# Dense U products from a float32r pair, and six resident PSUM banks for the dense V sums of layer 0

## The chip, the cores and the metric

The program runs as one kernel on one core of a Trainium2 chip. The metric is the device time of one execution in microseconds (us). PE is TensorE, DVE is VectorE, ACT is ScalarE, POOL is GpSimd and SP is the engine that issues most DMAs. The three timed runs of the kernel before gave 5172.91, 5163.15 and 5174.36 us, a median of 5172.91 us.

## The reference, cut to what matters

Two layers run over 768 tokens in layer 0 (256 of context, 512 of the latent stream) and over 512 in layer 1. Each layer ends in a PEER mixer: every token picks, for each of 8 heads, 16 of 16384 experts and sums over them.

```python
q = (hb @ wq).reshape(n, PEER_HEADS, 2, PEER_HALF)
s = jnp.einsum('thpk,hpnk->thpn', q, keys)          # scores against 2 x 128 keys
s1, i1 = lax.top_k(s[:, :, 0], 16); s2, i2 = lax.top_k(s[:, :, 1], 16)
cand = s1[..., :, None] + s2[..., None, :]          # 256 candidates, the best 16 kept
eidx, gw = ..., softmax(sc)                         # expert = i1 * 128 + i2
a = jnp.einsum('thkd,td->thk', u_tab[eidx], hb)     # row of U times the token
w = gelu(a) * gw
return jnp.einsum('thk,thkd->td', w, v_tab[eidx])   # weighted rows of V
```

The tables U and V are 16384 x 1024 float32 for each layer, 64 MiB each. Everything is float32.

## The kernel before, in words

A token tile has 128 tokens. Each layer treats its token tiles in two ways. Some are **dense**: the products with all 16384 rows of U are made on TensorE, GELU is applied to all of them, and in the second stage they are multiplied by a table of gates that is zero where an expert was not picked. The others are **fetched**: the 128 expert rows of each token are gathered by indirect DMA, and VectorE makes the products. `DENSE_TILES = (3, 2)`: layer 0 has 3 dense and 3 fetched tiles (ND = 384 dense tokens), layer 1 has 2 and 2 (ND = 256). The mixer has two large stages in each layer.

**Activation stage** (`stage_peer_activate`). A loop over 128 key rows i, which are called tiles here too: each is 128 rows of U by 1024 columns (512 KB), loaded by SP into a ring of three (`u_raw`). TensorE transposes it in two halves of four 128x128 blocks (`turn`, L1556) into one PSUM bank each, ScalarE copies each bank to `u_t` (`turned_out`, L1624), and TensorE multiplies it by `h_dense` (`products`, L1565, eight products of ND columns in float32). A float32 product is two matmul records in the trace. `h_dense` is made once by VectorE as `h_hi + h_lo` (L1829), two float32r parts that the stage is given. ScalarE applies GELU (L1631) and SP stores the result, 512*ND bytes. The order on TensorE in iteration i is: turn(i+1, half 0), products(i, half 0), gates, turn(i+1, half 1), products(i, half 1).

Beside it runs the fetched part. POOL issues one indirect DMA for each of 128*NG expert rows (L1539, 512 KB each, NG the number of fetched tiles) into a ring of eight. VectorE takes them in order, one fused product and sum of 128x1024 each (L1842), against the token tile that TensorE has turned into PSUM (`turn_h`, L1576 and L1577). Between its rows VectorE also does the top-k routing of the next token tiles, and one-hot columns for the gate table (`one_hots`, L1825). A **quad** is four dense tokens of the gate table: VectorE makes one operand (L1825), ScalarE the other (`first_hots`, L1660 four times and L1664), TensorE multiplies them (`gates`, L1598, eight records), and ScalarE copies the bank out (`keep`, L1648).

The class `Turns` plans in which iteration each of these **events** comes, from fixed costs (7.37 us for a tile in layer 0, 5.33 us in layer 1). Its events, counted from that code: in layer 0 `turn_h(1)` stands in tile 67 and `turn_h(2)` in tile 105, with 23 quads before the first, 37 between the two (five tiles have two quads), 28 in the tiles after it, and 8 more behind the last tile. In layer 1 `turn_h(1)` stands in tile 82, with 24 quads before it and 40 after it, one in a tile. Each engine runs its own list strictly in order: if VectorE is late, TensorE waits at the event, and the other way round.

**Mix stage** (`stage_peer_mix`). SP loads 128 rows of V (512 KB each, a ring of eight), the activations of each (192 KB in layer 0, 128 KB in layer 1) and, for every 16 of them, the gates (3 MB or 2 MB). VectorE multiplies activations by gates (`multiply`, L1980), TensorE multiplies by V (L1942). POOL fetches the expert rows of V (L1924, a ring of sixteen), and VectorE adds each, times its weight, to one of two sums of 128x1024 in PSUM banks 4 to 7 (`weighted_row`, L2004). SP may load the next group of four V rows when TensorE is done with an older group (`y_done`).

The dense sums need ND*8 columns in PSUM. In layer 1 these are 2048 columns, four banks, and stay there for the whole stage (`RESIDENT`). In layer 0 they are 3072 columns, more than four banks, so TensorE sums a group of four V rows in one bank at a time, and VectorE adds each bank to `x_t` (`add`, L1988, 256 times), after which TensorE may use it again (`y_added`).

## Time and profile before

| | |
|---|---|
| median of three timed runs | 5172.91 us |
| the profiled execution | 5142.85 us (span 5141.0 us) |
| PE busy | 4198.6 us, 82% of the span |
| PE weight loads busy | 3188.4 us, 62% |
| DVE busy | 3266.5 us, 64% |
| ACT busy | 1323.8 us, 26% |
| POOL busy | 1419.4 us, 28% |
| DMA | 1254.78 MB, mean 244 GB/s |

The profiled execution is one run; every duration below comes from it. Busy time of PE is the time in which at least one matmul is under way. A merged row of a timeline gives the start, the time until the last of its instructions ends, and their number. "DMA share" is the mean busy share of the 16 DMA engines. The activation stage of layer 0 runs from about 1136 to 2085 us of the span, its mix stage from there to about 2951 us; in layer 1 they run from about 3792 to 4487 us and from there to about 5105 us.

### The profile page before, as it was taken

What the parts mean: (1) busy time and instruction counts of PE and PEld (TensorE: products, weight loads), DVE (VectorE), ACT (ScalarE), POOL (GpSimd) and SP (SyncE); (2) the same over time, 40 slices, a digit from 0 to 9 for tenths busy, and PEclk for the clock granted to TensorE, in tenths of its full rate; (3) what the DMA queues carried; (4) which work ended last, traced back from release to release, by engine and by line L of the source; (5) the groups of instructions that cost most, each with busy time, mean ns of one, the idle gap of its engine ahead of it and who ended that gap; (6) DMA issues with size and microseconds to landing.
All of it is one profiled execution on the core that took longest, in us unless ns stands there. A gap on an engine that the chain in (4) does not pass through costs nothing. (4 is left out here: it accounts for less than half of the span.)

```text
span 5141.0 us, 59219 instructions
## 1 busy us (share of the span) xinstructions
PE 4198.6 (82%) x21780; PEld 3188.4 (62%) x21780; DVE 3266.5 (64%) x6621; ACT 1323.8 (26%) x2531; POOL 1419.4 (28%) x1387
## 2 busy tenths in 40 slices
PE   6977688779999998587888777756789998777786
PEld 5864687676666666344544463534678887666675
DVE  3145774319997778577887823493349967555565
ACT  2125222213444655000000021421223565400000
POOL 0000331003332445344444300060004334344341
PEclk8989898889999999698999887957889999988997
DMA  4120101237987999999999710133249999899995
GB/s 165 58 76 31 40 5 33 90 116 290 320 330 266 402 404 414 361 391 384 390 392 389 294 32 19 18 103 82 66 153 375 336 347 414 335 405 402 403 403 232
DMA packets 469170, 1254.78 MB, mean 244 GB/s; under 512 B 52094, under 2 KB 191092, under 8 KB 463252
## 3 DMA queue, kind: packets, MB, share of 16 engines
q0 software_dynamic: 184320, 671.17, 33.9%
q1 hardware_dynamic: 277944, 570.82, 30.4%
q10 hardware_dynamic: 6620, 9.01, 0.5%
q8 instruction: 175, 2.87, 0.2%
q14 instruction: 111, 0.91, 0.0%
HBM read 1147.59 MB, written 103.25 MB: 243 GB/s over the span
## 5 line engine op out<-in xcount | busy, mean ns | idle before, releaser
L1942 PE MATMUL banks<-acts_in,v_rows 128*128 128x384 f32 (+1 forms) x4096 | 1164.1, 447 | 300.7 <-DMA v_rows<-peer_v 173.2
L1942 PEld LDWEIGHTS banks<-acts_in,v_rows 128*128 128x128 f32 x4096 | 799.4, 197 | 665.1 <-DMA v_rows<-peer_v 193.9
L1565 PE MATMUL banks<-h_dense,u_t 128*128 128x384 f32 (+1 forms) x4096 | 1200.0, 437 | 0.0
L1539 POOL DMA_INDIRECT rows<-peer_u,expert x640 | 633.1, 989 | 1619.2 <-DVE weight L1842 805.8
L1565 PEld LDWEIGHTS banks<-h_dense,u_t 128*128 128x128 f32 x4096 | 748.3, 193 | 246.0 <-issue 2.4
L1842 DVE CUSTOM_DVE_ANT_0 rows<-rows,banks 128x1024 f32<-128x1024 f32 x640 | 765.4, 1211 | 194.1 <-DMA rows<-peer_u,expert 129.6
L1924 POOL DMA_INDIRECT v_fetched<-peer_v,expert x640 | 606.8, 948 | 861.1 <-DVE banks L2004 746.7
L2004 DVE SCALAR_TENSOR_TENSOR banks<-v_fetched,weight,banks 128x1024 f32<-128x1024 f32 x630 | 784.1, 1281 | 0.0
L1980 DVE TENSOR_TENSOR acts_in<-acts_in,gates 128x384 f32<-128x384 f32 (+1 forms) x256 | 124.8, 488 | 430.8 <-DMA acts_in<-activations 430.6
L1933 ACT COPY y_tok<-banks 128x1024 f32<-128x1024 f32 x5 | 5.1, 1012 | 1461.4 <-DVE banks L2004 1461.4
L1624 ACT COPY u_t<-banks 128x512 f32<-128x512 f32 x512 | 299.9, 586 | 289.2 <-PE banks L1556 286.4
L1556 PE MATMUL banks<-ident,u_raw 128*128 128x128 f32 x2048 | 314.7, 277 | 61.2 <-DMA u_raw<-peer_u 60.8
L1556 PEld LDWEIGHTS banks<-ident,u_raw 128*128 128x128 f32 x2048 | 252.6, 143 | 146.8 <-DMA u_raw<-peer_u 78.5
L1598 PEld LDWEIGHTS banks<-gate_hot,first_hot 128*128 128x128 f32 x1280 | 172.9, 199 | 59.9 <-issue 37.0
L1660 ACT ACTIVATE first_hot<-iota,slots 128x128 f32<-128x128 f32 x640 | 204.6, 397 | 0.0
L1598 PE MATMUL banks<-gate_hot,first_hot 128*128 128x128 f32 x1280 | 176.5, 284 | 32.4 <-ACT first_hot L1664 13.4
L1825 DVE TENSOR_SCALAR gate_hot<-iota,slots 128x128 f32<-128x128 f32 x640 | 190.7, 363 | 16.7 <-PE banks L1598 16.5
L1017 POOL TENSOR_TENSOR z<-expo,keep_k 128x384 f32<-128x384 f32 x28 | 30.8, 1106 | 600.0 <-ACT expo L993 600.0
L1648 ACT COPY part<-banks 128x512 f32<-128x512 f32 x160 | 93.7, 585 | 343.3 <-PE banks L1598 343.1
L1988 DVE SCALAR_TENSOR_TENSOR x_t<-banks,mod,x_t 128x384 f32<-128x384 f32 (+1 forms) x264 | 159.6, 607 | 15.8 <-DMA x_t<-x_kept 15.8
L1631 ACT ACTIVATE acts<-banks 128x384 f32<-128x384 f32 (+1 forms) x256 | 110.3, 431 | 165.5 <-PE banks L1565 161.6
L478 PE MATMUL banks<-h_hi,peer_wq_hi 128*128 128x512 f32 (+1 forms) x384 | 118.5, 363 | 26.1 <-DVE peer_wq_lo L509 22.1
(444 smaller groups left out, 5688.6 us busy)
## 6 DMA issues: line engine op xcount, KB each, us to landing
u_raw<-peer_u SPq DMA_DIRECT2D x256, 512.0 KB, 7.9
v_rows<-peer_v SPq DMA_DIRECT2D x256, 512.0 KB, 15.2
gate_table<-part SPq DMA_DIRECT2D x20, 2048.0 KB, 11.7
activations<-acts SPq DMA_DIRECT2D x128, 192.0 KB, 5.8
gates<-gate_table SPq DMA_DIRECT2D x8, 3072.0 KB, 22.8
acts_in<-activations SPq DMA_DIRECT2D x128, 192.0 KB, 12.2
peer_wq_in<-peer_wq SPq DMA_DIRECT2D x16, 1024.0 KB, 5.3
ada_ring<-ada_w SPq DMA_DIRECT2D x32, 512.0 KB, 4.1
```

What stands on the lines that cost most here:

```text
L1539: pool.indirect_dma_start(out=ring[:, s % U_RING, :], out_offset=None, in_=rows_of_u, in_offset=bass.IndirectOffsetOnAxis(ap=expert[:, t, ...
L1556: last = nc.tensor.transpose(ps[:, TURN + c:TURN + c + P], u_raw[:, i % U_ROWS, c:c + P], g.ident[:])
L1565: last = nc.tensor.matmul(out, u_t[:, i % 2, k * P:(k + 1) * P], h[:, k], start=(k == 0), stop=(k == DK - 1))
L1598: last = nc.tensor.matmul(out[:, j * P:(j + 1) * P], first_hot[:, q % HOTS, j], gate_hot[:, q % HOTS, j], start=True, stop=True)
L1624: nc.scalar.copy(u_t[:, i % 2, c:c + BANK], ps[:, TURN + c:TURN + c + BANK]).then_inc(ut_ready, 1)
L1660: last = nc.scalar.activation(first_hot[:, b, j], iota[:], ACT.Abs, bias=slots[:, 0, c + j:c + j + 1])
L1825: last = nc.vector.tensor_scalar(gate_hot[:, b, j], iota[:], slots[:, 1, c + j:c + j + 1], slots[:, 2, c + j:c + j + 1], ALU.is_equal, ALU ...
L1842: nc.vector.tensor_tensor_reduce(out=row, in0=row, in1=ps[:, H:H + D], scale=1.0, scalar=0.0, op0=ALU.mult, op1=ALU.add, accum_out=weight[ ...
L1924: pool.indirect_dma_start(out=ring[:, s % V_RING, :], out_offset=None, in_=rows_of_v, in_offset=bass.IndirectOffsetOnAxis(ap=expert[:, t, ...
L1942: return nc.tensor.matmul(y_at(m if RESIDENT else j // GROUP * DK + m), v[:, j % V_ROWS, m * P:(m + 1) * P], acts[:, j % V_ROWS], start=st ...
L1988: nc.vector.scalar_tensor_tensor(out=x, in0=y_at(u), scalar=g.mod[:, layer, 40 + m, stream:stream + 1], in1=x, op0=ALU.mult, op1=ALU.add). ...
L2004: last = nc.vector.scalar_tensor_tensor(out=acc(k % 2), in0=row, scalar=weight[:, t, k:k + 1], in1=acc(k % 2), op0=ALU.mult, op1=ALU.add)
```

## The change

It has two parts, one in each stage.

In the activation stage, in both layers, `h_dense` goes. Each transposed half of U is copied to `u_hi` in float32r by ScalarE (`keep_hi`). TensorE then adds minus `u_hi` onto the transposed half in PSUM (`rest`, one product of 512 columns with a negative identity), and ScalarE copies what is left to `u_lo` (`keep_lo`). The products become three float32r ones: `u_hi` with `hi` and with `lo`, `u_lo` with `hi`. The transposes stay as they are but open one accumulation for the bank. The order on both engines changes as the diff shows. `Turns` isn't changed.

In the mix stage of layer 0 the dense sums stay in six PSUM banks for the whole stage, and the two sums of the fetched rows move from PSUM to SBUF (`row_sums`). A piece of 384 columns that crosses the border of a bank is made as two matmuls, so a V row has twelve products (four of 384 columns, four of 256, four of 128) where it had eight of 384. `add` is done once for each of the eight pieces at the end. Layer 1 keeps its layout; it gets one more wait of TensorE ahead of the last transposes.

```diff
-        h = a.sb("h_dense", [P, DK, ND])
         u_raw = a.sb("u_raw", [P, U_ROWS, D])
-        u_t = a.sb("u_t", [P, 2, D])
+        minus_r = a.sb("minus_ident_r", [P, P], F32R)
+        u_hi = a.sb("u_hi", [P, 2, D], F32R)
+        u_lo = a.sb("u_lo", [P, 2, D], F32R)
...
-                    pe.wait_ge(ut_ready, 2 * i + half - 1)
+                    pe.wait_ge(lo_ready, 2 * i + half - 1)
                 for k in range(HALF):
                     c = (half * HALF + k) * P
-                    last = nc.tensor.transpose(ps[:, TURN + c:TURN + c + P], u_raw[:, i % U_ROWS, c:c + P], g.ident[:])
+                    last = nc.tensor.matmul(ps[:, TURN + c:TURN + c + P], u_raw[:, i % U_ROWS, c:c + P], g.ident[:],
+                                            start=(k == 0), stop=False, is_transpose=True, skip_group_check=True)
                 last.then_inc(turned, 1)

-            def products(i, half):
-                pe.wait_ge(ut_ready, 2 * i + half + 1)
+            def rest(i, half):
+                pe.wait_ge(hi_ready, 2 * i + half + 1)
+                c = half * HALF * P
+                nc.tensor.matmul(ps[:, TURN + c:TURN + c + BANK], minus_r[:], u_hi[:, i % 2, c:c + BANK],
+                                 start=False, stop=True, skip_group_check=True).then_inc(rest_ready, 1)
+
+            def acts_at(i):
+                return ps[:, ACTS + i % 2 * BANK:ACTS + i % 2 * BANK + ND]
+
+            def products_hi(i, half):
+                pe.wait_ge(hi_ready, 2 * i + half + 1)
                 if half == 0 and i >= 2:
                     pe.wait_ge(gelued, i - 1)
-                out = ps[:, ACTS + i % 2 * BANK:ACTS + i % 2 * BANK + ND]
                 for k in range(half * HALF, (half + 1) * HALF):
-                    last = nc.tensor.matmul(out, u_t[:, i % 2, k * P:(k + 1) * P], h[:, k], start=(k == 0),
+                    for n, h in enumerate((hi, lo)):
+                        nc.tensor.matmul(acts_at(i), u_hi[:, i % 2, k * P:(k + 1) * P], h[:, k, 0:ND],
+                                         start=(k == 0 and n == 0), stop=False)
+
+            def products_lo(i, half):
+                pe.wait_ge(lo_ready, 2 * i + half + 1)
+                for k in range(half * HALF, (half + 1) * HALF):
+                    last = nc.tensor.matmul(acts_at(i), u_lo[:, i % 2, k * P:(k + 1) * P], hi[:, k, 0:ND], start=False,
                                             stop=(k == DK - 1))
...
-            pe.wait_ge(ident_ready, 1)
+            pe.wait_ge(ident_ready, 2)
             turn_h(0)
-            turn(0, 0)
-            turn(0, 1)
-            pe.wait_ge(h_ready, 1)
+            for half in range(2):
+                turn(0, half)
+                rest(0, half)
             for i in range(KEYS):
-                if i + 1 < KEYS:
-                    turn(i + 1, 0)
-                products(i, 0)
-                gates(due(i))
-                if i + 1 < KEYS:
-                    turn(i + 1, 1)
-                products(i, 1)
+                for half in range(2):
+                    if i + 1 < KEYS:
+                        turn(i + 1, half)
+                    products_hi(i, half)
+                    if i + 1 < KEYS:
+                        rest(i + 1, half)
+                    products_lo(i, half)
+                    if half == 0:
+                        gates(due(i))
             gates(due(KEYS))
...
-            def turned_out(i, half):
+            def half_of(t, i, half):
+                c = half * HALF * P
+                return t[:, i % 2, c:c + BANK]
+
+            def keep_hi(i, half):
                 act.wait_ge(turned, 2 * i + half + 1)
                 if i >= 2:
                     act.wait_ge(acted, i - 1)
                 c = half * HALF * P
-                nc.scalar.copy(u_t[:, i % 2, c:c + BANK], ps[:, TURN + c:TURN + c + BANK]).then_inc(ut_ready, 1)
+                nc.scalar.copy(half_of(u_hi, i, half), ps[:, TURN + c:TURN + c + BANK]).then_inc(hi_ready, 1)
+
+            def keep_lo(i, half):
+                act.wait_ge(rest_ready, 2 * i + half + 1)
+                c = half * HALF * P
+                nc.scalar.copy(half_of(u_lo, i, half), ps[:, TURN + c:TURN + c + BANK]).then_inc(lo_ready, 1)
...
+            nc.scalar.activation(minus_r[:], g.ident[:], ACT.Copy, scale=-1.0).then_inc(ident_ready, 1)
+            for half in range(2):
+                keep_hi(0, half)
+                keep_lo(0, half)
             for i in range(KEYS):
                 if i:
                     gelu(i - 1)
                 if i + 1 < KEYS:
-                    turned_out(i + 1, 0)
+                    keep_hi(i + 1, 0)
+                    keep_lo(i + 1, 0)
                 keep(due(i))
                 if i + 1 < KEYS:
-                    turned_out(i + 1, 1)
-                if i + 1 < KEYS:
+                    keep_hi(i + 1, 1)
                     first_hots(due(i + 1))
+                    keep_lo(i + 1, 1)
...
-            nc.vector.tensor_tensor(h[:], hi[:, :, 0:ND].bitcast(F32), lo[:, :, 0:ND].bitcast(F32), ALU.add)\
-                .then_inc(h_ready, 1)
...
-    RESIDENT = ND * DK <= BANKS * BANK
+    assert ND * DK <= 6 * BANK
+    WHOLE = ND * DK <= BANKS * BANK
...
+        sums = None if WHOLE else a.sb("row_sums", [P, 2, D])
...
-            return ps[:, ACC + half * D:ACC + (half + 1) * D]
-
-        def y_at(u):
-            at = u % DK * ND if RESIDENT else u % BANKS * BANK
-            return ps[:, at:at + ND]
+            return ps[:, ACC + half * D:ACC + (half + 1) * D] if WHOLE else sums[:, half]
+
+        def y_at(m):
+            return ps[:, m * ND:(m + 1) * ND]
+
+        def pieces(m):
+
+            edges = [m * ND] + [b for b in range(0, 8 * BANK, BANK) if m * ND < b < (m + 1) * ND] + [(m + 1) * ND]
+            return list(zip(edges, edges[1:]))
...
-                    sp.wait_ge(y_done, groups_done(i - V_ROWS // GROUP + 1))
+                    sp.wait_ge(y_done, i - V_ROWS // GROUP + 1)
...
-            def product(j, m, start, stop):
-                return nc.tensor.matmul(y_at(m if RESIDENT else j // GROUP * DK + m),
-                                        v[:, j % V_ROWS, m * P:(m + 1) * P], acts[:, j % V_ROWS], start=start, stop=stop)
-
             for i in range(GROUPS):
-                if RESIDENT:
-                    for j in range(i * GROUP, (i + 1) * GROUP):
-                        ready(j)
-                        for m in range(DK):
-                            last = product(j, m, j == 0 and m * ND % BANK == 0,
-                                           j == KEYS - 1 and (m + 1) * ND % BANK == 0)
-                    last.then_inc(y_done, 1)
-                else:
+                for j in range(i * GROUP, (i + 1) * GROUP):
+                    ready(j)
                     for m in range(DK):
-                        u = i * DK + m
-                        if u >= BANKS:
-                            pe.wait_ge(y_added, u - BANKS + 1)
-                        for r in range(GROUP):
-                            if m == 0:
-                                ready(i * GROUP + r)
-                            last = product(i * GROUP + r, m, r == 0, r == GROUP - 1)
-                        last.then_inc(y_done, 1)
+                        for lo, hi in pieces(m):
+                            last = nc.tensor.matmul(ps[:, lo:hi], v[:, j % V_ROWS, m * P:(m + 1) * P],
+                                                    acts[:, j % V_ROWS, lo - m * ND:hi - m * ND],
+                                                    start=(j == 0 and lo % BANK == 0),
+                                                    stop=(j == KEYS - 1 and hi % BANK == 0))
+                last.then_inc(y_done, 1)
             pe.wait_ge(summed, NG)
-            if not RESIDENT:
-                pe.wait_ge(y_added, GROUPS * DK)
+            pe.wait_ge(y_added, DK)
...
-            def add(u):
-                dve.wait_ge(y_done, GROUPS if RESIDENT else u + 1)
-                if u == 0:
+            def add(m):
+                dve.wait_ge(y_done, GROUPS)
+                if m == 0:
                     dve.wait_ge(x_loaded, 16)
-                m = u % DK
                 x = g.x_t[:, m, col:col + ND]
-                nc.vector.scalar_tensor_tensor(out=x, in0=y_at(u), scalar=g.mod[:, layer, 40 + m, stream:stream + 1],
+                nc.vector.scalar_tensor_tensor(out=x, in0=y_at(m), scalar=g.mod[:, layer, 40 + m, stream:stream + 1],
...
-                    if u and not RESIDENT:
-                        add(u - 1)
-            if RESIDENT:
-                for m in range(DK):
-                    add(m)
-            else:
-                add(GROUPS * DK - 1)
+            for m in range(DK):
+                add(m)
```

## Rows read from the trace of the kernel before

**Rows 1.** Busy time of each engine by stretch: granted PE clock, DMA share, GB/s last.
```profile
1155.00:1560.00 405.00, 403.80 (x1700) 262.98 (x1699) 390.46 (x1365) 168.03 (x340) 143.89 (x136) 1.00 0.86 312
1865.00:2083.00 218.00, 179.09 (x820) 126.42 (x820) 185.99 (x397) 119.76 (x277) 112.83 (x120) 0.89 1.02 407
2083.00:2925.00 842.00, 678.44 (x2008) 390.26 (x2009) 642.72 (x756) 2.55 (x3) 367.06 (x384) 0.90 1.00 383
4215.00:4458.00 243.00, 217.73 (x1268) 193.79 (x1268) 194.27 (x412) 145.14 (x349) 112.40 (x120) 0.96 1.01 404
```

**Rows 2.** Waits, layer 0's activation stage: total us, times, longest.
```profile
DVE rows L1842 <- DMA rows<-peer_u,expert: 74.1, 62, 6.1
DVE rows L1842 <- PE banks L1577: 36.3, 2, 29.2
```

**Rows 3.** Timeline, end of layer 0's activation stage: last products, one of the last rows.
```profile
2034.76 2.75 PE L1565 MATMUL banks<-h_dense,u_t 128*128 128x384 f32 x8
...
2081.93 1.21 DVE L1842 CUSTOM_DVE_ANT_0 rows<-rows,banks 128x1024 f32<-128x1024 f32 x1
```

**Rows 4.** Timeline, a steady stretch of layer 0: turn, products, next turn.
```profile
1251.07 0.60 PE L1556 MATMUL banks<-ident,u_raw 128*128 128x128 f32 x4
1251.51 2.75 PE L1565 MATMUL banks<-h_dense,u_t 128*128 128x384 f32 x8
...
1254.09 0.60 PE L1556 MATMUL banks<-ident,u_raw 128*128 128x128 f32 x4
```

**Rows 5.** Timeline, a projection of layer 1 in float32r, 512 columns each.
```profile
2998.51 0.39 PE L478 MATMUL banks<-h_lo,od_in_hi 128*128 128x512 f32 x1
...
2998.74 0.39 PE L478 MATMUL banks<-h_hi,od_in_lo 128*128 128x512 f32 x1
```

**Rows 6.** Timeline, one tile with a quad in layer 1, from gates to gates.
```profile
4439.67 1.05 PE L1598 MATMUL banks<-gate_hot,first_hot 128*128 128x128 f32 x8
...
4440.76 0.58 ACT L1648 COPY part<-banks 128x512 f32<-128x512 f32 x1 [1.49 <-PE banks L1598]
...
4441.24 0.59 ACT L1624 COPY u_t<-banks 128x512 f32<-128x512 f32 x1
...
4443.92 0.58 ACT L1624 COPY u_t<-banks 128x512 f32<-128x512 f32 x1
...
4444.89 1.05 PE L1598 MATMUL banks<-gate_hot,first_hot 128*128 128x128 f32 x8
```

**Rows 7.** Waits, layer 1's activation stage.
```profile
PE banks L1556 <- DMA u_raw<-peer_u: 45.1, 21, 6.5
DVE weight L1858 <- ACT weight L1696: 27.9, 1, 27.9
DVE rows L1842 <- PE banks L1577: 25.5, 1, 25.5
```

**Rows 8.** DMA totals: the mix stage of layer 0, then 400 us of layer 1's.
```profile
DMA packets 104784, 322.63 MB, mean 374 GB/s; under 512 B 10400, under 2 KB 26784, under 8 KB 104608
...
DMA packets 55907, 161.04 MB, mean 403 GB/s; under 512 B 5708, under 2 KB 16868, under 8 KB 55888
```

**Rows 9.** Groups of instructions in layer 0's mix stage: busy, mean ns, idle before.
```profile
L1942 PE MATMUL banks<-acts_in,v_rows 128*128 128x384 f32 x2048 | 691.8, 501 | 169.0 <-DVE x_t L1988 127.0 <-DMA v_rows<-peer_v 41.5
L2004 DVE SCALAR_TENSOR_TENSOR banks<-v_fetched,weight,banks 128x1024 f32<-128x1024 f32 x378 | 472.7, 1281 | 0.0
...
L1988 DVE SCALAR_TENSOR_TENSOR x_t<-banks,mod,x_t 128x384 f32<-128x384 f32 x256 | 156.4, 611 | 15.8 <-DMA x_t<-x_kept 15.8
L1980 DVE TENSOR_TENSOR acts_in<-acts_in,gates 128x384 f32<-128x384 f32 x128 | 70.8, 553 | 181.7 <-DMA acts_in<-activations 181.6
```

**Rows 10.** Timeline: an indirect DMA's generation beside a VectorE operation with two SBUF inputs.
```profile
1666.47 2.29 DVE L1727 TENSOR_TENSOR x_t<-x_t,best_key 128x2048 f32<-128x2048 f32 x1
1666.82 2.75 POOL L1539 DMA_INDIRECT rows<-peer_u,expert  x1 [4.73 <-DVE weight L1842]
```

**Rows 11.** Timeline, start of layer 0's activation stage.
```profile
1145.47 3.60 DVE L1711 MAX8 best<-x_t 128x8 f32<-128x128 f32 x16 [5.79 <-DMA iota<-k_iota]
```

10 lines of the change are left out of this document (3 added, 7 removed).

## The prediction

> **What bounds the kernel now.** I read the busy shares by stretch first, then the waits of each activation stage, then short timelines, then the DMA totals of the mix stages.
>
> Activation stage of layer 0: until 1560 us PE is busy 403.8 of 405 us and DVE 390.5, with the DMA engines at 0.86; from 1865 us on the DMA engines are full (share 1.02) [rows 1]. The stage ends with DVE: its last rows run at 2082 us, while the last U products end at 2037 us [rows 3]. In between DVE lost 36.3 us waiting for `turn_h`, 29.2 us of them at once, and 74.1 us waiting for fetched rows [rows 2]. So PE sets the pace only as far as tiles 67 and 105, where DVE needs it; behind them it is DMA and DVE.
>
> Activation stage of layer 1: the end is PE's. DVE waited 27.9 us at the end for ScalarE, whose list stands behind PE's last tiles, and 25.5 us at `turn_h`. PE itself waited 45.1 us for U rows [rows 7]; in the second part the DMA engines are full (1.01) [rows 1].
>
> Mix stage of layer 0: DMA share 1.00 [rows 1], yet PE waits 127.0 us for the additions of DVE and DVE 181.6 us for activations [rows 9]. Here 322.63 MB are moved from 2085 to 2925 us, 384 GB/s; layer 1's mix stage, whose sums are already resident, holds 403 GB/s [rows 8].
>
> **Part 1, the products.** *PE alone.* In layer 0 a half costs 0.44 us for the transposes (1251.07 to 1251.51) and 2.58 for eight records of 384 columns, 3.02 in all [rows 4]. A float32r product of 512 columns takes 0.23 us, one record [rows 5]; in proportion, with a little fixed cost, I take 0.17 for 384 and 0.12 for 256 columns. The new half: 0.44 + 8*0.17 + 0.23 (`rest`) + 4*0.17 = 2.71 us, a tile 5.42 instead of 6.04, 0.62 less. In layer 1 a tile with a quad takes 5.22 us (gates to gates); without the gates (1.05 less a tail of 0.17, as in 2.75 against 2.58, makes 0.88) it is 4.34 [rows 4, 6]. New: 2*(0.44 + 8*0.12 + 0.23 + 4*0.12) = 4.22, only 0.12 less. The third product and `rest` eat the gain where the columns are few.
>
> *The chain over ScalarE.* `rest` needs `keep_hi` of the same half, so ScalarE's order counts for the first time. With a quad the list from one `keep` to the next is: keep, keep_hi, first_hots, keep_lo, gelu, keep_hi; then PE: rest, products_lo, gates; then keep again. Before, `keep` to the next copy took 0.48 us, and copy, first_hots and gelu 2.68 (4441.24 to 4443.92) [rows 6]. One more copy in the chain makes 0.48 + 2.68 + 0.48 = 3.64 until the second `keep_hi` starts, and 4.22 at its end (0.58). PE then adds, in layer 1, about 0.1 to start (4440.72 to 4440.76 is the other direction; an estimate), 0.23 + 0.48 + 0.88, and 0.2 for tail and hand-over: 6.1 us against 5.22, that is 0.9 more for each quad tile. In layer 0, gelu is 0.15 and products_lo 0.2 longer: 6.5 against 6.04 + 0.88 = 6.92, 0.4 less. With tiles of no quad between them the stall is the same: about 1.0 in layer 1, 0.2 in layer 0. The five tiles with two quads lengthen the chain by another first_hots of 2 us; I put them at 1.5 us more each.
>
> *Layer 0.* To tile 67: 67*0.62 = 41, less 23 stalls of 0.2, makes 36 us, more than the 29.2 DVE waited. What is late next is DVE itself: PE now waits at its events, and DVE only for the 16 matmuls of `turn_h`, some 2 us. Gain 27. To tile 105: 6*0.62 + 27*0.4 - 5*1.5 = 7 on PE, of 7.1 that DVE waited: gain 5. Behind it the DMA engines are full (1.02): nothing. The faster loop asks for U rows sooner, at a share of 0.86: I take 2 us off. Sum -30; bounds -36 (all of that wait) and 0 (DMA waits of rows take it).
>
> *Layer 1.* 64 tiles without a quad: -8. 64 with one: +0.9 each, +58. Start: two more copies and a `rest` for each half ahead of the first product, +1.5. So +51, against which the 45.1 us of waits for U rows stand: a slower loop gives each row more time. They occur where the DMA engines are full and tiles follow at 5.2 us; I let 28 of them go. Sum +23; bounds +6 (all of them gone) and +51 (none), and -14 if the chain doesn't bind. DVE's rows end earlier than PE either way.
>
> *At no cost.* The sum for `h_dense` on DVE falls away inside the wait for iota, of which 5.79 us are left after it [rows 11]. Were iota there at once, it would be worth some 3 us. The negative identity is one short ScalarE operation before PE starts, within rounding.
>
> **Part 2, the resident sums in layer 0.** Removed: 248 of 256 additions of 0.61 us (DVE, 151 us) and the wait of 127.0 us of PE behind them [rows 9]. Neither is the bound. What changes is that PE's groups no longer hang on DVE, which hangs on the activations that are loaded only after PE's group is done; that ring is what let the DMA engines fall to 384 GB/s. At 403 GB/s 322.63 MB take 800 us instead of 840: -40. Gates of 3 MB come at once here and 2 MB in layer 1, so I take 395 to 400 GB/s: 810 us, -30. Bounds -40 and 0. PE: twelve products of 3072 columns in all, no more columns than before, so 8*2*0.323 = 5.2 us a V row, 661 us in 128, under 810 even at the granted 0.90 (735). The tail keeps its length: seven additions leave the last group, seven come behind it.
>
> The fetched sums move to SBUF. A VectorE operation with two SBUF inputs takes 2.29 us for 2048 columns [rows 10], so 1.2 to 1.3 for 1024, as 1.281 now [rows 9]: nothing. But POOL is affected: beside such an operation the generation of an indirect DMA took 2.75 us; the operation ran 1.94 us more, and 0.81 followed [rows 10]. Each of 384 fetches can now wait so. With DVE on one row every 2.1 us (810/384), 1.28 of them busy, the mean extra is about half an operation for 6 in 10 fetches, 0.4 us, and 0.94 + 0.4 + 0.3 = 1.6 is under 2.1: hidden behind a ring of sixteen, unless the rival below is right. The Trainium skill speaks against this part: SBUF — State Buffer, "Who interferes with whom", says that a VectorE instruction with two SBUF inputs contends with a GpSimd instruction that reads SBUF. The trace agrees, with the 2.75 us. By the rule alone, a fetch behind every row costs what the lock rival gives.
>
> The added wait of PE (`y_added`, 8) has only the last transposes behind it, and in VectorE's order the additions already stand before what these need: nothing.
>
> **Sum.** -30 (activation, layer 0) -30 (mix, layer 0) +23 (activation, layer 1) +0 (mix, layer 1) = -37 us. The profiled execution of 5142.85 becomes 5106; it lay 30 us under the median of the runs, 5172.91, so for the median I give 5136.
>
> **The rivals.**
> 1. *ScalarE doesn't bind.* If its copies fit beside PE's products, layer 1 gives -10, layer 0 -36 and the mix -40: -86, 5087. For: ScalarE is busy only a quarter of the span. Against: the list above leaves it no slack in quad tiles. Chance 0.16.
> 2. *The mix stage was DMA-bound anyway.* The gates of layer 0 hold the rate at 384 GB/s: -7 in all, 5166. For: share 1.00 already. Against: layer 1's 403. Chance 0.13.
> 3. *ScalarE's order becomes the pace of both layers* (slower). Place: `rest` behind `keep_hi`. Price: layer 1 +51, since no DMA wait is absorbed; in layer 0 PE gains nothing until tile 67; mix -30: +21, 5194. It decides from a stall of 0.6 us in every tile of layer 0, where the 0.62 gained are gone. Against: layer 0's products are long enough to cover both copies. Chance 0.13.
> 4. *The port* (slower). If every fetch waits a whole operation: 1.28 + 0.81 + 0.3 = 2.39 us, times 384 makes 918 us, +78 in the mix instead of -30: +71, 5244. It decides from 2.1 us a fetch. Against: the fetch beside the long operation went on as soon as that had ended, so one behind each row keeps up with the rows [rows 10]. Chance 0.08.
> 5. *It doesn't do what it says*: float32r at 384 columns costs two passes, as float32. Then products rise by half, 12 instead of 8, and layer 0 alone is some +300. Against: [rows 5]. Chance 0.02.
>
> My forecast has 0.48. Faster by over 0.2% (10 us, about what a measurement can tell): 0.69; within it 0.12; slower 0.19. The range of 5083 to 5195 reaches rivals 1, 2 and 3 and leaves out 4 and 5.
>
> **What would show it.** Layer 0: DVE's wait for `turn_h` near 2 us twice, PE waiting for DVE at gates or at `turn_h`, stage 30 us shorter. Layer 1: quad tiles of 6.1 us gates to gates, PE waiting for ScalarE's `keep_hi` before `rest`, about 60 us in all; waits for U rows fallen to some 17 us; DVE waiting longer at `turn_h`. Mix of layer 0: 395 GB/s or more, PE waits only for V rows, POOL's fetches at a mean of 1.2 to 1.5 us. Wrong it would be if layer 1 becomes shorter, or if layer 0's stage doesn't follow its tile 67.

## The result, and the profile after

Seven runs of the changed kernel have a median of 5188.56 us (5183.52 to 5196.00), seven of the kernel before on the same chip 5169.28 us (5163.15 to 5177.75): a ratio of 1.0032, with a 95% interval of 1.0021 to 1.0043. The change made the kernel slower by 0.3%, where 5136 us were forecast. The range given, 5083 to 5195 us, holds the result; the direction was wrong.

The profiled execution took 5187.27 us (span 5185.4). It lies at its median; that of before lay 26 us under its own, so the two traces differ by 44 us where the medians differ by 19. Cut at the first MAX8 of each activation stage and at the first fetch of V rows:

| stretch | before | after | difference | forecast |
|---|---|---|---|---|
| up to layer 0's activation stage | 1145.5 | 1147.4 | +2 | 0 |
| activation, layer 0 | 940.6 | 965.2 | **+24.6** | -30 |
| mix of layer 0, up to layer 1's first work | 865.9 | 820.7 | -45 | -30 |
| layer 1 up to its activation stage | 849.2 | 854.6 | +5 | 0 |
| activation, layer 1 | 687.4 | 744.5 | **+57** | +23 |
| mix of layer 1 and output | 652.4 | 652.9 | 0 | 0 |

Busy times of the changed kernel's trace by stretch, with the columns of [rows 1] (PE, its weight loads, DVE, ACT, POOL, then the granted clock, DMA share and GB/s):

```profile
1155.00:1560.00 405.00, 381.37 (x2309) 367.01 (x2310) 392.76 (x1379) 233.32 (x457) 143.86 (x136) 0.96 0.86 310
1206.00:1214.00 8.00, 2.68 (x17) 2.33 (x15) 8.00 (x34) 0.58 (x1) 5.62 (x6) 0.86 1.03 414
1214.00:1224.00 10.00, 7.62 (x30) 6.96 (x31) 9.51 (x53) 6.09 (x9) 2.81 (x3) 0.60 1.00 376
2113.00:2932.00 819.00, 692.11 (x3096) 516.78 (x3096) 551.44 (x545) 3.14 (x3) 466.45 (x384) 0.92 1.00 394
4240.00:4500.00 260.00, 214.38 (x1615) 202.26 (x1615) 185.77 (x404) 181.84 (x414) 110.24 (x118) 0.97 0.96 373
```

The first line stands against 403.80 us of busy PE at a clock of 1.00. Each product is cheaper now, but PE is idle for 24 us of 405 and has lost clock. The last but one is the mix stage: less of DVE (551 us against 643) and a shorter stretch. The last shows ScalarE at 182 of 260 us, with PE idle for 46.

The waits in layer 0's activation stage (total, times, longest), against [rows 2]:

```profile
DVE rows L1871 <- DMA rows<-peer_u,expert: 59.1, 53, 5.5
DVE rows L1871 <- PE banks L1594: 55.8, 2, 35.5
DVE weight L1887 <- ACT weight L1727: 6.3, 1, 6.3
PE banks L1564 <- ACT u_hi L1647: 30.3, 15, 7.7
PE banks L1557 <- DMA u_raw<-peer_u: 23.8, 8, 4.1
PE banks L1564 <- issue: 18.8, 11, 2.8
```

and in layer 1's, against [rows 7]:

```profile
PE banks L1564 <- ACT u_hi L1647: 54.7, 56, 3.8
PE banks L1557 <- DMA u_raw<-peer_u: 27.2, 13, 4.4
PE banks L1564 <- issue: 15.8, 13, 5.0
DVE gate_hot L1856 <- PE banks L1615: 98.8, 34, 6.6
DVE weight L1887 <- ACT weight L1727: 35.3, 1, 35.3
DVE rows L1871 <- PE banks L1594: 29.6, 1, 29.6
```

L1564 is `rest`, L1647 keep_hi, L1594 `turn_h`. In layer 0, DVE's two waits for `turn_h` (35.5 and 20.3 us) did not shrink to 2 us each; together they grew from 36.3 to 55.8. In layer 1, PE waits 56 times for keep_hi, a wait that the kernel before did not have, and DVE, which waited 16.5 us there for gates, waits 98.8.

One quad tile of layer 1, gates to gates, against [rows 6]:

```profile
4425.34 1.05 PE L1615 MATMUL banks<-gate_hot,first_hot 128*128 128x128 f32 x8
...
4426.43 0.59 ACT L1676 COPY part<-banks 128x512 f32<-128x512 f32 x1 [0.78 <-PE banks L1615]
4426.94 0.59 ACT L1647 CAST u_hi<-banks 128x512 fp32r<-128x512 f32 x1
4427.42 1.28 ACT L1688 ACTIVATE first_hot<-iota,slots 128x128 f32<-128x128 f32 x4
4428.73 0.72 ACT L1692 ACTIVATE first_hot<-first_hot,iota 128x512 f32<-128x512 f32 x1
4429.36 0.57 ACT L1652 CAST u_lo<-banks 128x512 fp32r<-128x512 f32 x1
4429.83 0.38 ACT L1659 ACTIVATE acts<-banks 128x256 f32<-128x256 f32 x1
4430.10 0.58 ACT L1647 CAST u_hi<-banks 128x512 fp32r<-128x512 f32 x1
...
4431.55 1.05 PE L1615 MATMUL banks<-gate_hot,first_hot 128*128 128x128 f32 x8
```

It takes 6.21 us, and ScalarE's list runs through it without a gap, as the forecast had it (6.1).

The DMA total of layer 0's mix stage, against [rows 8], and its groups, against [rows 9]:

```profile
DMA packets 104756, 322.45 MB, mean 394 GB/s; under 512 B 10384, under 2 KB 26768, under 8 KB 104592
```

```profile
L1978 PE MATMUL banks<-acts_in,v_rows 128*128 128x384 f32 (+2 forms) x3072 | 687.9, 387 | 116.9 <-DMA v_rows<-peer_v 107.6 <-DVE acts_in L1999 9.3
L2022 DVE SCALAR_TENSOR_TENSOR row_sums<-v_fetched,weight,row_sums 128x1024 f32<-128x1024 f32 x378 | 474.4, 1282 | 122.4 <-DMA v_fetched<-peer_v,expert 114.5 <-issue 7.0
L1956 POOL DMA_INDIRECT v_fetched<-peer_v,expert x384 | 466.8, 1216 | 342.2 <-DVE row_sums L2022 212.7 <-issue 107.5 <-DVE row_sums L2020 22.0
```

PE's wait of 127.0 us for DVE's additions is gone, and nearly all that both engines still wait for is DMA (107.6 of PE's 116.9 us). The mean of 394 includes both ends of the window; within it most fortieths run at 403 to 406 GB/s.

### The profile page after: what moved, and what is told of

It reads as the page before. It is cut to its first block and busy times, and to the rows that moved or that the text cites. A ratio compares the mean times of both kernels' runs of the same rounds, so it can differ in the third digit from the quotient of the medians.

```text
span 5185.4 us, 66652 instructions
## 1 busy us (share of the span) xinstructions
PE 4175.1 (81%) x25364; PEld 3565.4 (69%) x25364; DVE 3145.6 (61%) x6371; ACT 1597.2 (31%) x3045; POOL 1519.3 (29%) x1387
## 3 DMA queue, kind: packets, MB, share of 16 engines
q8 instruction: 203, 3.33, 0.3%
## 5 line engine op out<-in xcount | busy, mean ns | idle before, releaser
L1978 PE MATMUL banks<-acts_in,v_rows 128*128 128x256 f32 (+2 forms) x5120 | 1160.6, 389 | 248.7 <-DMA v_rows<-peer_v 239.3
L1576 PE MATMUL banks<-h_hi,u_hi 128*128 128x384 f32 (+1 forms) x2048 | 655.3, 336 | 0.0
L1576 PE MATMUL banks<-h_lo,u_hi 128*128 128x384 f32 (+1 forms) x2048 | 609.9, 314 | 0.0
L2022 DVE SCALAR_TENSOR_TENSOR row_sums<-v_fetched,weight,row_sums 128x1024 f32<-128x1024 f32 x378 | 474.4, 1282 | 122.4 <-DMA v_fetched<-peer_v,expert 114.5
L1576 PEld LDWEIGHTS banks<-h_lo,u_hi 128*128 128x128 f32 x2048 | 397.1, 194 | 0.0
L1576 PEld LDWEIGHTS banks<-h_hi,u_hi 128*128 128x128 f32 x2048 | 397.1, 194 | 0.0
L1582 PE MATMUL banks<-h_hi,u_lo 128*128 128x384 f32 (+1 forms) x2048 | 390.8, 314 | 0.0
L1582 PEld LDWEIGHTS banks<-h_hi,u_lo 128*128 128x128 f32 x2048 | 350.7, 192 | 22.7
L1647 ACT CAST u_hi<-banks 128x512 fp32r<-128x512 f32 x512 | 301.1, 588 | 126.9 <-PE banks L1557 101.1
L1564 PE MATMUL banks<-u_hi,minus_ident_r 128*128 128x512 f32 x512 | 224.6, 439 | 119.8 <-ACT u_hi L1647 85.0
L2022 DVE SCALAR_TENSOR_TENSOR banks<-v_fetched,weight,banks 128x1024 f32<-128x1024 f32 x252 | 311.5, 1282 | 0.0
L1856 DVE TENSOR_SCALAR gate_hot<-iota,slots 128x128 f32<-128x128 f32 x640 | 187.4, 360 | 107.6 <-PE banks L1615 101.9
```

Of the source, the lines that this page charges most:

```text
L1564: nc.tensor.matmul(ps[:, TURN + c:TURN + c + BANK], minus_r[:], u_hi[:, i % 2, c:c + BANK], start=False, stop=True, skip_group_check=True) ...
L1576: nc.tensor.matmul(acts_at(i), u_hi[:, i % 2, k * P:(k + 1) * P], h[:, k, 0:ND], start=(k == 0 and n == 0), stop=False)
L1582: last = nc.tensor.matmul(acts_at(i), u_lo[:, i % 2, k * P:(k + 1) * P], hi[:, k, 0:ND], start=False, stop=(k == DK - 1))
L1647: nc.scalar.copy(half_of(u_hi, i, half), ps[:, TURN + c:TURN + c + BANK]).then_inc(hi_ready, 1)
L1856: last = nc.vector.tensor_scalar(gate_hot[:, b, j], iota[:], slots[:, 1, c + j:c + j + 1], slots[:, 2, c + j:c + j + 1], ALU.is_equal, ALU ...
L1978: last = nc.tensor.matmul(ps[:, lo:hi], v[:, j % V_ROWS, m * P:(m + 1) * P], acts[:, j % V_ROWS, lo - m * ND:hi - m * ND], start=(j == 0 a ...
```

## Experiments

Ratios are against the kernel before on the same chip. Its median was 5170 us beside e1 to e4, 5192 beside e5 to e8, 5173 beside e9 to e12, 5184 beside e13 to e15. Kernels of different groups ran on different chips or at different times, so a difference across groups has two readings, by the times and by the ratios; where they differ, both are given. The traces have one execution of each kernel: stage 0 of the same code took 940.6 and 951.2 us (before, e1). "Stage 0" and "stage 1" are the activation stages of the two layers, in the profiled execution of each kernel. "To tile 66" is the time from the first gelu of layer 0 to the 67th, the last ahead of the tile whose `turn_h` DVE waits for.

| kernel | us | ratio (95%) | stage 0 | to tile 66 | stage 1 |
|---|---|---|---|---|---|
| before | 5169 | 1 | 940.6 | 421.7 | 687.4 |
| changed | 5189 | 1.0032 (1.0021 to 1.0043) | 965.2 | 423.9 | 744.5 |
| e1 mix part alone | 5125 | 0.9910 (0.9892 to 0.9928) | 951.2 | 425.6 | 691.7 |
| e2 changed, layer 1 old | 5137 | 0.9932 (0.9914 to 0.9951) | 966.1 | | 691.8 |
| e3 `rest` late | 5161 | 0.9984 (0.9972 to 0.9996) | 956.4 | 412.0 | 728.3 |
| e4 e3, layer 1 old | 5128 | 0.9922 (0.9905 to 0.9939) | 953.9 | | 691.2 |
| e5 e3 without Abs | 5147 | 0.9907 (0.9891 to 0.9924) | 949.0 | | 736.5 |
| e6 e1 without Abs | 5124 | 0.9868 (0.9852 to 0.9885) | 952.4 | | 694.6 |
| e7 e3, first one-hots on DVE in layer 1 | 5139 | 0.9900 (0.9882 to 0.9919) | 956.3 | | 705.2 |
| e8 e3 with four U rows | 5107 | 0.9829 (0.9813 to 0.9846) | 937.2 | 406.0 | 696.9 |
| e9 e1 with four U rows | 5082 | 0.9819 (0.9798 to 0.9839) | 941.1 | 422.0 | 667.7 |
| e10 changed, four U rows | 5145 | 0.9943 (0.9919 to 0.9967) | 952.4 | 416.1 | 708.8 |
| e11 e7 with four U rows | 5078 | 0.9816 (0.9795 to 0.9837) | 929.2 | 404.5 | 667.1 |
| e12 e4 with four U rows | 5071 | 0.9802 (0.9777 to 0.9827) | 927.2 | 404.3 | 659.1 |
| e13 e12 without Exp | 5066 | 0.9778 (0.9753 to 0.9804) | 921.2 | 400.7 | 657.5 |
| e14 e12, Exp moved | 5075 | 0.9798 (0.9768 to 0.9828) | 933.8 | 403.8 | 657.0 |
| e15 e12 again | 5068 | 0.9787 (0.9754 to 0.9820) | 931.0 | 404.9 | 664.3 |
| e16 e12, fetches late | 5158 (one run) | | 978.9 | | 695.6 |

**The parts apart.** e1 is the kernel before with the new `stage_peer_mix`; e2 calls the old function for layer 1:

```diff
-stage_peer_activate(nc, g, layer, hi, lo, scores_d, ...
+(stage_peer_activate if layer == 0 else stage_peer_activate_whole)(
+    nc, g, layer, hi, lo, scores_d, ...
```

> The kernel before with only the resident sums of layer 0's mix stage; both activation stages as before. Theory A (the mix part does its work alone, the loss lies in the activation stages): the mix stage of layer 0 falls from 866 us to about 821, as in the changed kernel, and nothing else moves: 5169 - 45 = 5124 us. Rival B (the mix stage only looked faster because the activation stage ahead of it was longer, for instance rows fetched ahead): less than half of it is left, 5150 or more. My forecast had -30 for this part: 5139.

> The changed kernel with the old products (float32, one copy, no rest) in layer 1 alone. Theory A (the float32r products cost in both layers: 57 us in layer 1 and about 20 in layer 0): layer 1's activation stage is back at 687 us, the whole at 5169 - 45 + 20 = 5144, so slower than the kernel with the mix part alone by about 20. Rival B (the +24.5 us of layer 0's activation stage in the changed kernel's profile were one execution's accidents, and the -30 forecast holds else): about 5169 - 45 - 30 = 5094, faster than with the mix part alone.

The mix part alone gives 45 us, all that the changed kernel's trace shows for it, so theory A holds. e2 is 12 us above e1, so the products of layer 0 cost about that where -30 was forecast (the two intervals overlap a little; the traces say +15). From e2 to the changed kernel it is 52 us: layer 1. The three are the +19 measured, cut in pieces: -45 + 12 + 52. In e1 stage 0 is 951 us without any change to it, so 10 us of the +24.6 above are the difference between two executions.

**`rest` later.** The same work in another order:

```diff
                     products_hi(i, half)
-                    if i + 1 < KEYS:
-                        rest(i + 1, half)
                     products_lo(i, half)
                     if half == 0:
                         gates(due(i))
+                    if i + 1 < KEYS:
+                        rest(i + 1, half)
...
                     keep_hi(i + 1, 0)
-                    keep_lo(i + 1, 0)
                 keep(due(i))
                 if i + 1 < KEYS:
+                    keep_lo(i + 1, 0)
                     keep_hi(i + 1, 1)
```

> The changed kernel with `rest` moved behind products_lo and gates on TensorE, and keep_lo of the first half behind keep on ScalarE: the same work, only the order. Theory A (TensorE waits for ScalarE's list before `rest`, and each such wait also costs clock): the 54.7 us that TensorE waited for u_hi in layer 1 fall below 10, the stage from 744 to about 695; in layer 0 the short waits go and the long ones are shortened by some 1.5 us each, stage 965 to about 940: in all 5188 - 50 - 25 = about 5113. Rival C (the rows of U are what sets layer 1, and the waits only change their name): the waits for u_raw grow from 27 us back to 45 or more, layer 1 keeps at least 30 of its 57 us, layer 0 stays: 5160 or more.

> Old products in layer 1, and in layer 0 the float32r products with `rest` behind products_lo and gates. Theory A: layer 0's activation stage gets 25 us shorter than in the run with the old layer 1 alone, some 940 us as before the change, so about 5120, level with the mix part alone. Rival D (the long stalls of ScalarE, in which nothing it waited for was late, are what ate the gain, and no order of the work shortens them): as the run with the old layer 1 alone, within 5 us. If neither holds and the forecast's pace is reached: -30 more, 5095.

The order is worth about 25 us (1.0032 to 0.9984), a third of the 75 that theory A had: 9 in layer 0's stage and 16 in layer 1's, by the traces. e4 lies 9 us under e2, between its two theories and not clear of noise (the intervals overlap). PE's waits in e3's layer 1 show where the rest went:

```profile
PE banks L1557 <- DMA u_raw<-peer_u: 46.3, 20, 6.5
PE banks L1564 <- ACT u_hi L1647: 21.2, 22, 2.6
PE banks L1564 <- issue: 12.1, 7, 6.8
```

The wait for ScalarE fell from 54.7 to 21.2 us (theory A had under 10), and the wait for U rows rose from 27.2 to 46.3, as rival C said. Rival C also has the total (5161, against its 5160 or more) and the 41 us that layer 1 keeps of its 57; it had layer 0 unchanged, which the 9 us there speak against.

**ScalarE's load.** e5 and its control e6 leave four Abs out of every one-hot and make the one-hot with the Relu alone; e7 moves the whole of it to DVE in layer 1:

```diff
+                if FIRST_DVE:
+                    for j in range(QUAD):
+                        last = nc.vector.tensor_scalar(first_hot[:, b, j], iota[:], slots[:, 0, c + j:c + j + 1], None,
+                                                       ALU.is_equal)
+                    last.then_inc(first_ready, 1)
```

> As the run with `rest` late in both layers (5161 us), but ScalarE leaves out the four Abs of every one-hot (1.28 us for each quad; the gate table it makes is not the reference's). Nothing is taken from TensorE, VectorE or the DMA engines. Theory A (where every tile has a quad, the tile is as long as ScalarE's list, 5.4 to 5.8 us against 5.1 of work on TensorE): layer 1's activation stage falls from 728 to about 695 us, and in layer 0 the tiles with two quads from 9.7 to about 7.5: the whole 5161 - 33 - 10 = 5118. Rival C (U rows and the lower clock set the pace): less than 10 us in all, 5151 or more.

> The control: the kernel with the mix part alone (old products, 5125 us) without the same four Abs. Theory A: with one copy for each half ScalarE's list is shorter than TensorE's work already, so nothing in layer 1 (5.2 us a quad tile stays), and at most some 5 us in layer 0, where TensorE waited 17.6 us for one-hots: 5120 to 5125. Rival E (ScalarE held both kernels to the same extent, so leaving the Abs out says nothing on the change): as much as the run above gains, 5100 or less.

> As the run with `rest` late in both layers, but in layer 1 VectorE makes the first one-hots too (four operations of 0.36 us a quad, 92 us in all) and ScalarE none (2.0 us a quad less). Theory A: ScalarE's list no longer holds the tiles; TensorE's own 5.1 and 4.2 us return and layer 1's activation stage is 690 to 700 us instead of 728, the whole about 5130. Rival F: VectorE, busy 537 of 710 us there, is now late with the gates and the rows: the waits of TensorE for one-hots grow beyond 40 us and the stage stays at 725 or more, the whole at 5160 or more.

The control did nothing in layer 1 (694.6 us): with the old products ScalarE does not bind. In e5 half of layer 1's quad tiles (from gelu to gelu) take 5.08 us or less (5.41 in e3), PE's own pace, but their mean is 6.38 (6.04 in e3): the time given back is waited for elsewhere, 41.7 us for U rows and 34.6 for keep_hi, and the stage, 736.5 us in the profiled execution, is no shorter. That execution lay 13 us above the median of its kernel, so part of this is its own; the median, 5147 us, is near rival C's 5151 and far from theory A's 5118. e7 took 23 us off stage 1, and off the whole 23 by the times and 43 by the ratios; it lies near its theory A, and rival F fell. ScalarE's load matters then, at 20 us or more of layer 1's 52; it isn't all.

**A fourth row of U.** One number, `U_ROWS` 3 to 4. A row takes 4 KB of each partition. The kernel before has no room for it in layer 0 unless something else gives way. The change gave up h_dense (12 KB in layer 0) for another copy of U and an identity (8.5 KB), and with the 3.5 KB left over it fits. For the control e9 the ring of one-hots is cut from four to three in layer 0.

> As the run with `rest` late in both layers, with four rows of U ahead instead of three. Rival C (the rows of U, which TensorE waited for 24 us in layer 0 and 46 in layer 1): the waits fall by half or more, and the whole by 25 us or more, to 5135. Theory A: they stand where the DMA engines are full, so a deeper ring only moves them; 5155 to 5161.

> The control to the four rows of U: the old products in both layers and the mix part, with four rows of U in the ring (in layer 0 a ring of three one-hots instead of four gives the room, 4 KB of a partition, since h_dense is there). Theory G (the fourth row is worth the same to either kind of products): layer 1's activation stage 692 - 30 = 662 us, layer 0's 951 - 15 = 936: 5125 - 45 = 5080, ahead of the 5107 of the split products with four rows. Theory H (only the split products, whose tiles are shorter and stop oftener, need the fourth row): no more than 10 us better than with three rows, 5115 or more.

> The changed kernel with four rows of U, its order untouched (`rest` ahead of products_lo). Theory A (ScalarE's order costs 27 us whatever the ring): 5107 + 27 = 5134. Rival C (the rows of U were the whole cause, and the order mattered only through them): 5107 to 5112, as with `rest` late.

> Both remedies: `rest` late, four rows of U, and VectorE making the first one-hots in layer 1. If the two causes are separate, their gains add: 5107 - 20 = 5087, layer 1's activation stage 675 us. If ScalarE's list and the rows are the same wait seen twice: 5100 or more.

> Split products with `rest` late in layer 0, old products in layer 1, four rows of U in both. Layer 0's stage as in the kernel with four rows (937 us); layer 1's by theory G 662, by theory H 692: 5107 - 35 = 5072 or 5107 - 5 = 5102.

The fourth row gives 42 to 61 us of the whole against the same kernel with three by the times, 43 to 80 by the ratios; no pair ran side by side. Stage 1 falls by 31 us in e8, 24 in e9, 36 in e10, 38 in e11, 32 in e12. Theory A's "it only moves them" was wrong, and theory G right: the old products (e9, and layer 1 of e12) gain most of what the split ones do. The order of the work counts beside it, from e10 to e8 by 38 us (59 by the ratios), more than the 27 that theory A had. ScalarE's relief (e11) adds 29 by the times, 30 in stage 1 of the traces, but 7 by the ratios. In e8's layer 0 not one wait of PE for a U row is left, and in its layer 1 these:

```profile
PE banks L1564 <- ACT u_hi L1647: 37.7, 28, 8.4
PE banks L1564 <- issue: 11.6, 10, 3.6
PE banks L1557 <- DMA u_raw<-peer_u: 8.2, 4, 3.1
```

With rows out of the way, the layers can be compared with less between them. Layer 1: old products 668, 659, 664 us (e9, e12, e15); split ones 709 as changed (e10), 697 with `rest` late (e8), 667 with ScalarE relieved (e11). Split products never beat the old ones at 256 columns; at best they draw level. Layer 0: old 941 (e9); split 937, 929, 927 and 931 with `rest` late (e8, e11, e12, e15), 952 as changed (e10). At 384 columns they gain about 10 us, if the order is right; that rests on one execution with the old products, and between e9 and e12 as a whole (5082 and 5071 us, beside each other) the intervals overlap. In the order of the change, stage 0 never gains.

**The long stop.** In layer 0, tiles 7 to 9 take 28.1 us in the changed kernel, where three tiles in steady state take 16.5; 18.1 and 20.6 in the kernel before and in e1, where three take 18.0. e13 puts Gelu in the place of Exp, e14 moves it, and e16 lets POOL begin later:

```diff
-                ... ACT.Exp).then_inc(soft_out, 1)
+                ... ACT.Gelu).then_inc(soft_out, 1)
...
                     keep_hi(i + 1, 1)
+                if i == 8:
+                    soft(0)
+                if i in softs:
+                    soft(softs[i])
                 if i + 1 < KEYS:
                     first_hots(due(i + 1))
                     keep_lo(i + 1, 1)
-                if i == 8:
-                    soft(0)
-                if i in softs:
-                    soft(softs[i])
...
+            pool.wait_ge(turned, 2 * 16 + 2)
             for s in range(plan.rows):
                 fetch(s)
```

> The kernel with the split products and `rest` late in layer 0, old products in layer 1 and four rows of U (5071 us), with a Gelu in place of each Exp of the gates: as long an operation, and ScalarE never reloads its tables (2 loads of 1.28 us for each of ten; the gates are not the reference's). Theory T (the table loads stand in ScalarE's list ahead of what `rest` waits for): three of them lie ahead of tile 66 in layer 0, so the 404 us to there become 396, and the long stop at tile 8 goes with the first of them: 5071 - 8 = 5063. Rival S (the stop at tile 8 has nothing to do with the table; it comes with the first fetches of rows, when ScalarE stands for 5 to 9 us with nothing it waits for): tile 8 is as long as before, and the whole within 5 us of 5071.

> The same kernel with Exp moved ahead of keep_lo of the second half in layer 0, behind the copy that `rest` needs next. Theory T: the two table loads fall beside products, TensorE's three waits of 2.8 us for u_hi ahead of tile 66 go, DVE waits 8 us less at turn_h: 5071 - 5 = 5066. Rival: keep_lo and the next keep_hi come later instead, and the waits stay: 5071.

> The kernel that the two above are changed from, run beside them on the same chip: 5071 us, 0.980 of the kernel before. Where it differs by over 5 us from that, the chip is the reason, and the two above are to be read against this one.

> The kernel with four rows of U, split products with `rest` late in layer 0 and old products in layer 1 (5068 us), where POOL begins the row fetches of each activation stage only when tile 16 has been turned, some 50 us later in layer 0 and 10 to 30 in layer 1. DVE and with it the stages get longer by about as much. Rival S in full (ScalarE's stop is brought on by the first row fetches): no stop at tile 8, and one of 4 to 12 us that begins 6 to 14 us after the first fetch wherever that now lies. If the stop belongs to a place in ScalarE's program or to the time since the stage's start: it stays at tile 8, some 60 us into the stage.

The first fetches and the stop, ScalarE and POOL of the changed kernel:

```profile
1197.24 1.11 POOL L1540 DMA_INDIRECT rows<-peer_u,expert  x1 [357.60 <-DVE expert L1833]
...
1205.02 0.58 ACT L1647 CAST u_hi<-banks 128x512 fp32r<-128x512 f32 x1 [1.23 <-PE banks L1557]
1212.85 0.58 ACT L1652 CAST u_lo<-banks 128x512 fp32r<-128x512 f32 x1 [7.25 <-DMA ada_first<-ada_w]
1215.74 0.58 ACT L1647 CAST u_hi<-banks 128x512 fp32r<-128x512 f32 x1 [2.31 <-remote]
1217.21 0.59 ACT L1652 CAST u_lo<-banks 128x512 fp32r<-128x512 f32 x1 [0.89 <-PE banks L1564]
1217.82 1.28 ACT L1698 ACT_TABLE_LOAD   x1
1219.11 0.31 ACT L1698 ACTIVATE gate<-gate 128x128 f32<-128x128 f32 x1
1219.44 1.28 ACT L1659 ACT_TABLE_LOAD   x1
1220.73 0.49 ACT L1659 ACTIVATE acts<-banks 128x384 f32<-128x384 f32 x1
```

and the same in e13, which loads no tables here:

```profile
1205.28 0.59 ACT L1647 CAST u_hi<-banks 128x512 fp32r<-128x512 f32 x1
1217.53 0.59 ACT L1652 CAST u_lo<-banks 128x512 fp32r<-128x512 f32 x1 [11.65 <-DMA ada_first<-ada_w]
```

The stop stays without the tables (11.65 us), so rival S is right on it. The table loads are a second, smaller cost: 4 us to tile 66 (404.6, the mean of e12 and e15, to 400.7), half of theory T's 8, though five Exps stand there (behind gelus 8, 20, 34, 49 and 64) and not three; the whole (5066 against 5068 us) shows no difference. Moving Exp gave nothing that can be told.

e16, ScalarE again:

```profile
1253.80 0.59 ACT L1648 CAST u_hi<-banks 128x512 fp32r<-128x512 f32 x1
1258.34 0.58 ACT L1653 CAST u_lo<-banks 128x512 fp32r<-128x512 f32 x1 [3.95 <-DMA ada_first<-ada_w]
1258.83 0.50 ACT L1660 ACTIVATE acts<-banks 128x384 f32<-128x384 f32 x1
1263.31 0.58 ACT L1648 CAST u_hi<-banks 128x512 fp32r<-128x512 f32 x1 [3.98 <-remote]
1266.96 0.59 ACT L1653 CAST u_lo<-banks 128x512 fp32r<-128x512 f32 x1 [3.07 <-DMA ada_first<-ada_w]
```

The first fetch now starts at 1248.47 us. Tiles 7 to 9 take 20.5 us (27.6 in e12), 4 over three steady tiles, of which the tables' 2.9 are the greater part. ScalarE stands three times for 3 to 4 us from 1254.4 on, 6 us behind the fetch, where one stop of 4 to 12 us was expected; in layer 1 it stands from 3888.1 to 3897.5, 7 us behind a first fetch at 3881.2. So the stop moves with the fetches, and it belongs neither to a place in the program nor to the time since the start. Looked for in the other traces, it is there in each of e1 to e15, in both layers: ScalarE's longest gap of that stretch, 4 to 12 us, begins 6 to 14 us behind the first fetch. Only the trace of the kernel before lacks it, in both layers: its longest gaps there are the usual ones of 2.4 and 1.7 us. e1 has the same activation stages and has the stop (5.0 and 6.5 us), so the fetches alone don't bring it on each time. Its absence may be part of why the execution of the kernel before was a fast one.

## Why the prediction was wrong, point by point

**Mix of layer 0: mechanism right, term too small.** -45 against -30. I had taken 395 to 400 GB/s for larger gate transfers; most of the stretch runs at 403 to 406, that is layer 1's rate, and my own bound of -40 was passed. POOL's fetches rose to a mean of 1.22 us from 0.96, at the low end of the 1.2 to 1.5 that I gave, and hid behind the ring. The price of a DVE row didn't change with its sums in SBUF (1.282 against 1.281). The 0.26 us more for each fetch are the wait behind such a row: the 352 fetches that overlap a DVE row took 1.24 us, the other 32 took 0.94, as all of them did in layer 1, whose sums are in PSUM. The Trainium skill, SBUF — State Buffer, "Who interferes with whom", has the rule that two SBUF inputs of VectorE contend with a GpSimd instruction that reads SBUF, and the trace agrees. If each fetch waited out a whole operation it would have taken 2.1 us (1.28 + 0.81, rival 4), and the trace speaks against that.

**Products of PE alone: right for a tile, wrong for 66 of them. This is the step that failed.** A tile without a quad takes 5.54 us (forecast 5.42) in layer 0, of which half is 0.36 + 1.48 + 0.23 + 0.70, and 4.2 (4.22) in layer 1. But I multiplied the steady tile by 67 and gave it out as a gain of 36 us; measured, the way to tile 66 became 2 us longer, and 8 counted from the stage's start. I assumed PE would stay as busy as it was: 403.8 of 405 us. Every term that the old products had covered came out:
- ScalarE's stop with the first fetches: tiles 7 to 9 lose 11.6 us over three steady tiles, where the old products lost 0 (no stop in that trace) to 3 (e1). Before, PE could still do half a tile of products; now `rest` stands ahead of them in its order.
- Exp with its two table loads, 2.87 us in ScalarE's list, five times up to tile 66: PE waits 2.8 us for u_hi behind two of them (at 1374 and 1476 us). I costed no wait at them. The Trainium skill, ScalarE: Activation LUTs, "What ACT_TABLE_LOAD costs", gives 1.28 us and a drain of 1.38 behind it; the 1.28 agrees, and no drain shows here: Exp starts 1.29 us after the load did.
- U rows: 6.8 us in the first 400, which before were 1.2. I had allowed 2.
- The clock: 0.96 instead of 1.00 between 1155 and 1560 us, that is half speed (1.2 GHz instead of 2.4) for some 8% of them. Half of those 32 us is 16, the most that it can have cost; laid over PE's busy time, the clock record gives 11. From 1166 to 1206 us the clock was 1.00; in the two rows of the stop it is 0.86 and 0.60, and in the first of them PE was busy for 2.7 of 8 us. The kernel before was busy all through (8.0 of 8) and stayed at 1.00.
- The start: the first gelu came 17.7 us into the stage, 12.2 before. I costed the identity at nothing, which is right (0.2 us), but not the four hops between PE and ScalarE before the first product, in which PE works at half clock (a product every 0.32 us instead of 0.175).

From the stage's start to the 67th gelu it is 441.5 us against 433.9, 8 more where 36 less were forecast. Of these 44, idle time of PE is 24 (25 against 1), the clock 11 and the later start 5. The last 4 are a size: the steady tile gained 0.5 us without a quad and 0.4 with one, 32 in all and not 36. (Against e1's trace the way is 4 us longer, not 8.) What was late next was therefore not DVE but PE still: DVE's wait at the first `turn_h` grew from 29.2 to 35.5 us.

Behind tile 105 I had put nothing, as the DMA engines are full there. But the last DVE row ends 14 us later than before and the stage 25: 32 of the 49 us that PE waits ahead of `rest` lie behind 1560 us, and from the 105th gelu to the last it is 191.4 us instead of 178.6 (186.2 in e1). The changed stage also ends with a wait of DVE for ScalarE (6.3 us), which was 0.6. With `rest` late and four rows the way to tile 66 is 16 to 21 us shorter (406 and 404 against 422 to 426), and about 10 of that reach the stage.

**Layer 1: mechanism right, term too small.** The quad tile (6.21 us against 6.1) and PE's waits for keep_hi (54.7 against some 60) came as forecast. The 28 us of U row waits that a slower loop was to absorb were 18 (45.1 to 27.2). On top stand 15.8 us before `rest` that the profile lays to nothing, and a first gelu 15.6 us into the stage instead of 10.5 (e1). Measured: +52 (e2 to the changed kernel), my bound for "nothing absorbed" being +51.

**The rivals.** Rival 3, 5194 us, names the place and gives the time within 6 us: ScalarE's order is the pace of both layers, layer 1 at +51, layer 0 without a gain. Its mechanism held in layer 1 alone. Its -30 for the mix was too small (-45) and its 0 in layer 0 too kind (+12 by e2), so the nearness of its sum is in part luck. I gave it 0.13, since "layer 0's products are long enough to cover both copies". They are, in a steady tile; the copies aren't what stood there when it counted. Rival 1 fell (e3 and e7 show that ScalarE binds layer 1), rival 2 with e1, rival 4 with POOL's 1.22 us, rival 5 with a product each 0.175 us.

**What stays open.** By what way ScalarE is stopped behind the row fetches. In 31 of the 34 longest gaps (16 experiments and the changed kernel, two layers each) the signal of TensorE that ScalarE waits for is recorded 0.02 us before ScalarE goes on, but 1 to 10 us after the modelled end of the product that gives it; for the gap that ends at 1212.85, 6.7 us after `rest`. So by the trace ScalarE was ready and its signal came late. Whether TensorE's products ended later than the trace models, or the signal itself was held up, no run shows.

One guess was a late block of instructions. The Trainium skill, Runtime: NRT & Kernel Launch, "Instruction fetch mechanics", says that each engine's instructions are brought in blocks of 16 KiB over a DMA queue of its own while it runs, at a cost that is mostly hidden; the page of the profile agrees on the size for one instruction queue (203 packets, 3.33 MB), while the other has packets of 8 KB (113, 0.93 MB). The traces speak against the guess: the packet that is nearest to the end of the stop starts at 1213.0, after ScalarE has gone on; in 17 of the 34 gaps no packet of an instruction queue lands at all; and the kernel before has such a packet too, 14.5 us behind its first fetch, and no stop. Nor did a run price the clock by itself.

## What to carry to other kernels

A faster inner loop is worth its steady gain only while the engine is fed without a gap: count first what the slow loop was covering (an Exp with its tables, a copy that is late once in eight tiles, a ring one row short), since each becomes visible at full price and a part of the clock with it. When a step is split so that another engine must answer in the middle of it, put as much independent work as there is between the question and the answer: moving `rest` behind products_lo and gates cost nothing and gave 25 us. And look at what a change frees: 3.5 KB of a partition made room for a fourth row of the ring, which gave 42 to 61 us, several times what the split products gave at their best. The best kernel here (ahead of e9 by less than can be told) is the mix part, split products with `rest` late at 384 columns, whole ones at 256, and four rows: 5068 to 5071 us, 0.979 to 0.980 of the kernel before.

## What the runs showed of the hardware

- A float32r product starts every 0.175 us at 384 columns and every 0.12 at 256 at full clock, 0.32 at 384 at half. `rest`, the negative of a rounded half added to its open transposes, costs 0.23 us and no more.
- Behind the first of a burst of row fetches by POOL, ScalarE, which has no transfer of its own in them, stood for 4 to 12 us in every trace but one, for a signal of TensorE that is recorded late; e16 moved the fetches by 50 us and the stop with them. The profile lays this to a transfer of another stage (ada_first), to "remote" or to "issue"; where it comes again in each kernel says more than the name beside it.
- The unchanged kernel ran at 5170 us beside e1 and at 5192 beside e6 on another chip, while these two came out alike (5125 and 5124). Ratios from different batches are no finer than 0.4% here.
